# Heads 4 to 7 of an RG-LRU input projection in three one-pass products, with a ring of 12 weight slots

## Chip, cores and metric

One Trainium2 chip, eight cores, one launch. Every core reads the same weights from memory on its own and computes the 128 positions that it owns. The time is that of the device in microseconds (us), of the slowest of the eight cores; runs of one kernel are compared by their median.

## What is computed

A decoder trunk of two layers, width 1024, 1024 positions, in float32. Each layer starts with an RMS norm that is scaled and shifted by a modulation computed from the condition c. Cut to what matters here:

```
mod = silu(c) @ mod_w[layer] + mod_b[layer]          # shift, scale, gate
h = rmsnorm(x, norm_g[layer]) * (1 + scale) + shift
# layer 0
xa, ga, gb_post, gc_pre, v, gb = split(h @ w_in)      # 8 heads of 128 channels each
ya = rg_lru(causal_dwconv(xa, conv_w, conv_b), ...)   # two gates, then a scan over positions
yb = gb_post * causal_dwconv(gc_pre * v, sc_conv_w)
x = x + gate * (concat(ya * silu(ga), yb * silu(gb)) @ w_out)
# layer 1: v, g = split(h @ w_in); windowed means of v, a grouped product, * silu(g), @ w_out
# last: rmsnorm(x)
```

## The kernel before

Channels lie on the partitions, positions along the row. The scan needs the past, so the part `xa` of layer 0 is computed for a window of S = 1024 positions on every core; all other projections only for the last TN = 143 (or ZN = 145) positions of it.

**PE's order** is written out by hand. `first_heads` makes xa of heads 0 to 2. Heads 3 to 7 (i = 0 to 4 in the code) are made by `head_step`: one step is one block of 128 input channels, two products 128x512 in plain float32; eight steps make a head. The first ten steps run in a row, the others one by one between the products of the loop over j (heads 0 to 7). An iteration j of PE is: token_unit gc, step, v, step, ga, step, gbp, gate product, step, gate product, gb, step. After 40 steps, with j = 5, the steps are used up. Then come `layer0_out` (units out0, 16 of them), the units pv and pg of layer 1, grp, and `project` (units out1).

**Weights** come through a ring of RING = 19 slots of 512 KB. `weight_units` gives the order of the units; SP issues one DMA for each, in that order, and ahead of unit n it waits until unit n - RING is used: by PE (`unit_full`), or by DVE for units of a modulation (`mod_used`). A late modulation is one pass of DVE over such a unit (`late_modulation`): 8 of them give one of four vectors: gate of layer 0, scale of layer 1, shift of layer 1, gate of layer 1, 32 in all. Before, four stand in each of the iterations j = 0 to 5 (`LATE_AT`), and eight between the pv units. The weights of heads 3 to 7 have three slots of their own (`xr`), whose loads stand in SP's order as well.

**DVE's iteration** j begins with `gate_b(j-1)`, which reads the psum bank of the unit gb of j-1 and frees it (`gb_done`), then `gated_input(j-1)`, and ends with the late modulations. The bank of gb(j-1) is the one that PE needs for v(j). **ACT's iteration** ends with SIGB (a sigmoid of gb), the first tap of the next convolution, an Exp and a Sqrt, each of these two with a load of its table.

**Rounded parts** exist in the last product already: ACT copies a weight unit into a float32r buffer (the rounded part), DVE subtracts to get the rest, and `project` makes three one-pass products (hi by hi, lo by hi, hi by lo) in place of one float32 product.

Line numbers in the rows are those of the kernel before. The names that the steps touch: L984 head_step, L1016 token_unit, L996 gate_product, L1088 layer0_out, L1169 to L1171 project; on DVE L615 a modulation, L737 SGB in gate_b, L709 the scan, L712 what follows it, L826 X1 of layer 0's end; on ACT L507 SIGB, L461 convolve, L515 Exp, L517 Sqrt, L471 keep_head; on SP L357 the ring's DMA.

Of the kernel before, what the change touches and what calls it, by code (L numbers as in the profile page):

```python
# [20 lines left out]
GB = 4  # L21
# [11 lines left out]
QUARTERS = 4  # L33
RING = 19
XR_SLOTS = 3
# [6 lines left out]
MODS = ((0, 2), (1, 1), (1, 0), (1, 2))  # L42
LAST_LATE = (len(MODS) - 1) * KB

LATE_AT = {j: range(4 * min(j, 6), 4 * min(j + 1, 6)) for j in range(HEADS)}
REST = HEADS - AHEADS
# [30 lines left out]
def weight_units():  # L77

    units = [("mod_first", k) for k in range(2 * KB)]
    for j in range(HEADS):  # L80
        units += [("tok", len(KINDS) * j + n) for n in range(4)]
        units += [("mod_late", n) for n in LATE_AT[j]]
        units.append(("tok", len(KINDS) * j + 4))
    units += [("out0", n) for n in range(2 * KB)]
    for n in range(PB):
        units.append(("pv", n))
        if n % 2:
            units.append(("mod_late", LAST_LATE + n // 2))
    units += [("pg", n) for n in range(PB)]
    units += [("grp", n) for n in range(PB // 2)] + [("out1", n) for n in range(2 * KB)]  # L90
    return units


def build(nc, ins, out):
# [21 lines left out]
    with ExitStack() as ctx:  # L116
# [30 lines left out]
        xa_const = sb("xa_const", [P, AHEADS])  # L147
        x_tail = sb("x_tail", [P, KB, TN])
        y0 = sb("y0", [P, 2 * HEADS, TN])
        raw_g = sb("raw_g", [P, G_SLOTS, 2 * P])  # L150
# [13 lines left out]
        with ExitStack() as phase:  # L164
# [11 lines left out]
            SG = sb("SG", [P, GROUPS, HALF], F32, phase)  # L176
        bufs = sb("bufs", [P, XA_SLOTS * XW + 5 * S])
        h = sb("h", [P, KB, S])
# [8 lines left out]
        XA = [bufs[:, n * XW:n * XW + LEAD + S] for n in range(XA_SLOTS)]  # L187
        XC, R, A, G = [buf(0), buf(1)], buf(2), A_[:, :], [buf(3), buf(4)]
        M = [M_[:, n, :] for n in range(2)]
# [3 lines left out]

        X1T, final_row, X2 = A, rstd_row, M[1]
        SIGG = flat(SQ1)[:, 0:2 * HALF].rearrange("p (a b) -> p a b", a=2)
# [34 lines left out]
        normed = sem("normed")  # L230
        h_ready = sem("h_ready")
        unit_full = sem("unit_full")
        first_used = sem("first_used")
# [81 lines left out]
        def released(unit):  # L315
# [3 lines left out]
            return unit_full, FULL[unit]  # L319

        def xr_landed(i):
            return xr_in[i % XR_SLOTS], 16 * (i // XR_SLOTS + 1)
# [15 lines left out]
        def _(sp):  # L338
# [13 lines left out]
            for n, unit in enumerate(UNITS):  # L352
                kind, at = unit
                if n >= RING:
                    sp.wait_ge(*released(UNITS[n - RING]))
                width = ins[kind].shape[2]
                sp.dma_start(slot(unit)[:, 0:width], ins[kind][at]).then_inc(slot_in[n % RING], 16)  # L357
                if kind == "mod_first" and at < KB:
                    sp.dma_start(h[:, at, :], ins["x"][at]).then_inc(x_in[at], 16)  # L359
                if kind == "mod_first" and at < KB and at % 2 == 0:  # L360
                    q = at // 2
                    sp.dma_start(flat(w_first[:, 2 * q:2 * q + 2, :]), ins["xa_first"][q]).then_inc(first_in[q], 16)
                if unit == ("mod_first", 2 * KB - 1):
                    xr_load(0)
                    sp.dma_start(masks[:, :], ins["masks"]).then_inc(masks_in, 16)
                    gate_load(0)
                    gate_load(1)
                if kind == "tok" and at % len(KINDS) == 3:
                    j = at // len(KINDS)
                    if j + 2 < HEADS:  # L370
                        gate_load(j + 2)
                    if j + 1 < REST:
                        xr_load(j + 1)
                if unit == ("tok", len(KINDS) * HEADS - 1):
                    sp.wait_ge(normed, KB)
                    sp.dma_start(final_row[:, :], ins["final_row"]).then_inc(rows2_in, 16)
# [26 lines left out]
        def _(act):  # L403
# [37 lines left out]
            for k in range(KB):  # L441
# [32 lines left out]
            convolve(0)  # L474
            keep_head(0)

            for j in range(HEADS):
# [98 lines left out]
        def _(dve):  # L576
# [211 lines left out]
            normalise(KB - 1)  # L788
            keep_xa(2)
            dve.wait_ge(masks_in, 16)  # L790
            edges(0)

            for j in range(HEADS):
# [22 lines left out]
                for n in LATE_AT[j]:  # L816
                    late_modulation(n)
            gate_b(HEADS - 1)
# [37 lines left out]
            for n, g in enumerate(GORDER):  # L856
                for k in (2 * n, 2 * n + 1):
                    late_modulation(LAST_LATE + k)
                values = V[:, GB * g:GB * (g + 1), :]
# [73 lines left out]
        def _(pe):  # L933
# [34 lines left out]
            def head_step():  # L968

                i, k = divmod(steps_made[0], KB)  # L970
                steps_made[0] += 1
                if i >= REST:
                    return
                if k == 0:
                    pe.wait_ge(*xr_landed(i))
                    if i > 1:
                        pe.wait_ge(xa_set, AHEADS + i)
                    else:
                        pe.wait_ge(*((const_kept, 1) if i else (row_kept, 1)))
                if i == 0:  # L980
                    pe.wait_ge(h_ready, k + 1)
                for half in range(2):
                    cols = slice(half * HALF, (half + 1) * HALF)
                    ins_ = nc.tensor.matmul(psum[:, REST_BANK[i > 0] + half, :], xr[:, i % XR_SLOTS, k * P:(k + 1) * P], h[:, k, cols],  # L984
                                            start=k == 0, stop=k == KB - 1)
                if k == KB - 1:
                    ins_.then_inc(xa_full, 1)
# [21 lines left out]
            def token_unit(kind, j):  # L1009

                unit = tok(kind, j)
                bank = token_bank((kind, j))
                pe.wait_ge(*landed(unit))
                n = ZN if kind in ("gc", "v") else TN
                for k in range(KB):
                    ins_ = nc.tensor.matmul(psum[:, bank, 0:n], slot(unit)[:, k * P:(k + 1) * P],  # L1016
                                            h[:, k, S - n:], start=k == 0, stop=k == KB - 1)
                ins_.then_inc(unit_full, 1)
# [258 lines left out]
```

## Time and profile before

| | us |
|---|---|
| median of 3 runs | 384.35 (384.1 to 385.03) |
| the profiled execution, its own time | 383.66 |
| its span on the slowest core, core 3 | 381.8 |
| spans of the eight cores | 380.1 to 381.8 |
| PE busy (matmul) | 369.2, 97% of the span |
| DVE busy | 250.6, 66% |
| ACT busy | 167.4, 44% |
| moved by DMA | 95.62 MB, mean 250 GB/s |

The rows come from one profiled execution on the slowest core; time 0 is its first instruction. A float32 product is recorded as two matmuls, a product of rounded parts as one. Busy time of PE says that it was never waiting, not that it ran at its peak. The page shows the chain of work that ended last; where a row of it starts at the end of the row before, nothing was waited for.

### The profile page before, as it was taken

The numbers are of one execution on the slowest core, as the hardware profiler recorded it, in microseconds if no ns is written. First come the engines' busy times: TensorE is split into PE (matmuls) and PEld (weight loads), VectorE is DVE, ScalarE is ACT, GpSimd is POOL, SyncE is SP. The second block draws the span as 40 slices with busy tenths as digits, with TensorE's granted clock in tenths as the row PEclk, the third lists the DMA queues.
The fourth block names the chain that finished last, engine by engine and source line by source line (L and its number), as shares of the span: only waits on it lengthen the run. The fifth ranks groups of instructions, "written<-read, shape, count | busy, mean of one in ns | idle before, by whom it ended". The sixth has DMA issues, their size and how long they took to land.

```text
span 381.8 us, 5419 instructions; the slowest of 8 cores (380.1 to 381.8 us)
## 1 busy us (share of the span) xinstructions
PE 369.2 (97%) x2132; PEld 284.4 (74%) x2132; DVE 250.6 (66%) x453; ACT 167.4 (44%) x193; POOL 1.1 (0%) x13
## 2 busy tenths in 40 slices
PE   8999899999999999999999899999999999999992
PEld 8644445557576767766675778999999999999772
DVE  2677999015679597878879599641258852087863
ACT  4465327420563709265472868801151101072851
POOL 1000000000000000000000000000000000000000
PEclk9999999999999999999999999999999999999998
DMA  7999999985196886939896867389739999999101
GB/s 209 319 339 341 343 297 338 337 305 185 49 284 232 245 321 157 344 88 305 258 298 207 253 212 221 112 235 348 265 133 325 334 333 342 324 330 319 76 0 55
DMA packets 27528, 95.62 MB, mean 250 GB/s; under 512 B 3056, under 2 KB 4208, under 8 KB 27504
## 3 DMA queue, kind: packets, MB, share of 16 engines
q1 hardware_dynamic: 27504, 95.29, 76.9%
q8 instruction: 17, 0.28, 0.3%
q14 instruction: 7, 0.06, 0.1%
HBM read 94.75 MB, written 0.52 MB: 250 GB/s over the span
## 4 chain that ended last, share of the span: by engine, by line
PE 81%; DVE 6%; SPq 5%; DMA 5%; ACT 1%; issue 1%; ACTq 0%
PE psum L1016 21%; PE psum L984 18%; PE psum L1088 8%; PE psum L1129 8%; PE psum L1138 7%; PE psum L996 7%; DMA h<-in_x 5%; PE psum L1152 4%; SPq L357 2%; DVE ring L615 2%; PE psum L1171 2%; PE psum L1170 2%; PE psum L1169 2%; SPq L359 2%; DVE h L644 2%; PE psum L962 1%
## 5 line engine op out<-in xcount | busy, mean ns | idle before, releaser
L1016 PEld LDWEIGHTS psum<-h,ring 128*128 128x128 f32 x640 | 82.7, 190 | 17.2 <-issue 15.3
L1016 PE MATMUL psum<-h,ring 128*128 128x143 f32 (+1 forms) x640 | 83.8, 286 | 1.1 <-ACT bufs L471 1.1
L984 PE MATMUL psum<-h,xr 128*128 128x512 f32 x160 | 74.3, 593 | 0.1
L615 DVE SCALAR_TENSOR_TENSOR ring<-ring,c_row 128x1024 f32<-128x1024 f32 x48 | 56.5, 1220 | 5.8 <-DMA ring<-in_mod_first 5.7
L984 PEld LDWEIGHTS psum<-h,xr 128*128 128x128 f32 x160 | 28.5, 190 | 25.6 <-issue 25.6
L943 PE MATMUL psum<-h,w_first 128*128 128x512 f32 x96 | 41.7, 592 | 0.0
L943 PEld LDWEIGHTS psum<-h,w_first 128*128 128x128 f32 x96 | 18.1, 190 | 22.0 <-issue 21.5
L1088 PE MATMUL psum<-y,ring 128*128 128x143 f32 x256 | 32.3, 284 | 0.0
L1088 PEld LDWEIGHTS psum<-y,ring 128*128 128x128 f32 x256 | 31.8, 189 | 0.0
L675 DVE SCALAR_TENSOR_TENSOR bufs<-bufs,params 128x1024 f32<-128x1024 f32 x24 | 30.8, 1282 | 0.6
L1129 PE MATMUL psum<-H,ring 128*128 128x143 f32 (+3 forms) x256 | 30.1, 279 | 0.7 <-ACT H L527 0.7
L1129 PEld LDWEIGHTS psum<-H,ring 128*128 128x128 f32 x256 | 29.9, 190 | 0.9 <-issue 0.9
L996 PE MATMUL psum<-bufs,raw_g 128*128 128x512 f32 x64 | 29.7, 592 | 0.0
L1138 PE MATMUL psum<-H,ring 128*128 128x128 f32 x256 | 28.7, 275 | 0.0
L1138 PEld LDWEIGHTS psum<-H,ring 128*128 128x128 f32 x256 | 28.7, 192 | 0.0
L882 DVE TENSOR_TENSOR ring_lo<-ring,w_hi 128x1024 fp32r<-128x1024 f32 x16 | 19.1, 1222 | 12.0 <-ACT w_hi L547 11.8
L547 ACT ACTIVATE w_hi<-ring 128x1024 fp32r<-128x1024 f32 x16 | 16.8, 1057 | 16.6 <-DMA ring<-in_out 12.8
L492 ACT ACTIVATE bufs<-psum,params 128x1024 f32<-128x1024 f32 x8 | 8.9, 1114 | 30.1 <-PE psum L996 30.1
L996 PEld LDWEIGHTS psum<-bufs,raw_g 128*128 128x128 f32 x64 | 11.6, 190 | 11.5 <-issue 11.5
L709 DVE TENSOR_TENSOR_SCAN M<-A,bufs 128x1024 f32<-128x1024 f32 x8 | 18.3, 2291 | 0.3
L717 DVE COPY GC<-psum 128x145 f32<-128x145 f32 x8 | 2.5, 310 | 21.4 <-PE psum L1016 21.4
L826 DVE SCALAR_TENSOR_TENSOR X<-psum,gate,x_tail 128x143 f32<-128x143 f32 x8 | 2.9, 367 | 19.1 <-PE psum L1088 19.1
(132 smaller groups left out, 416.1 us busy)
## 6 DMA issues: line engine op xcount, KB each, us to landing
ring<-in_tok SPq DMA_DIRECT2D x40, 512.0 KB, 10.6
ring<-in_mod_late SPq DMA_DIRECT2D x32, 512.0 KB, 8.6
ring<-in_out SPq DMA_DIRECT2D x32, 512.0 KB, 10.6
ring<-in_mod_first SPq DMA_DIRECT2D x16, 512.0 KB, 18.1
ring<-in_pv SPq DMA_DIRECT2D x16, 512.0 KB, 6.9
ring<-in_pg SPq DMA_DIRECT2D x16, 512.0 KB, 11.4
h<-in_x SPq DMA_DIRECT2D x8, 512.0 KB, 17.1
ring<-in_grp SPq DMA_DIRECT2D x8, 512.0 KB, 15.1
```

The costliest lines, as they stand in the source:

```text
L547: nc.scalar.activation(w_hi[:, n % HI_SLOTS, :], slot(("out1", n)), ACT.Copy).then_inc(w_hi_ready, 1)
L615: nc.vector.scalar_tensor_tensor(out=slot(unit), in0=slot(unit), scalar=1.0, in1=c_row[:, :], op0=ALU.mult, op1=ALU.mult, accum_out=mods[: ...
L675: nc.vector.scalar_tensor_tensor(out=XC[i % 2], in0=XA[i % XA_SLOTS][:, LEAD - back:LEAD - back + S], scalar=par("conv_w", (LEAD - back) * ...
L709: nc.vector.tensor_tensor_scan(H[i % 2], A, u, 0.0, ALU.mult, ALU.add).then_inc(scan_done, 1)
L882: nc.vector.tensor_tensor(rest_of(("out1", n)), slot(("out1", n)), w_hi[:, n % HI_SLOTS, :].bitcast(F32), ALU.subtract)\
L943: ins_ = nc.tensor.matmul(psum[:, 2 * head + half, :], w_first[:, k, head * P:(head + 1) * P], h[:, k, cols], start=k == 0, stop=k == KB - 1)
L984: ins_ = nc.tensor.matmul(psum[:, REST_BANK[i > 0] + half, :], xr[:, i % XR_SLOTS, k * P:(k + 1) * P], h[:, k, cols], start=k == 0, stop=k ...
L996: ins_ = nc.tensor.matmul(psum[:, 2 + 2 * which + half, :], raw_g[:, i % G_SLOTS, at], XC[i % 2][:, cols], start=True, stop=True)
L1016: ins_ = nc.tensor.matmul(psum[:, bank, 0:n], slot(unit)[:, k * P:(k + 1) * P], h[:, k, S - n:], start=k == 0, stop=k == KB - 1)
L1088: ins_ = nc.tensor.matmul(psum[:, OUT_BANK[m], 0:TN], slot(("out0", n))[:, k * P:(k + 1) * P], y0[:, (1 - part) * HEADS + k, :], start=(pa ...
L1129: ins_ = nc.tensor.matmul(psum[:, n % 8, 0:TN - before], slot(unit)[:, k * P:(k + 1) * P], H1[:, k, before:], start=k == 0, stop=k == KB - 1)
L1138: ins_ = nc.tensor.matmul(psum[:, n, m * P:(m + 1) * P], slot(unit)[:, k * P:(k + 1) * P], H1[:, k, HALO:], start=(m, k) == (0, 0), stop=k ...
```

## The change

1. `head_step` for heads 4 to 7 (i = 1 to 4) takes h and the weights in two rounded parts, `h_hi`, `h_lo` and `xw_hi`, `xw_lo`, and makes three float32r products for each float32 one. Head 3 stays in float32.
2. ACT makes h_hi: blocks 0 to 3 after the shift of h, 4 to 7 after `keep_head(0)`. DVE makes h_lo, and a copy of the last 145 columns of h (`h_tail`, read by the token units), since h_lo is laid over h.
3. The weights' parts: `round_head(i)` on ACT and `head_rest(i)` on DVE. Head 4's stand ahead of the loop; those of heads 5, 6 and 7 at the end of the iterations j = 0, 1 and 2 of both engines. They lie in `w_hi`.
4. RING is 12 in place of 19. G moves into `gate_row` and `rstd_row`; `final_row` goes into `c_row` and is loaded late. The loads of `xr` stand one iteration earlier.
5. Late modulations: three per iteration (j = 0 to 5), eight (`OUT_LATE`) on DVE after the last scan and ahead of X1, with their units between out0 1 to 8, and six (`PV_LATE`) between the pv units.

```diff
-RING = 19
+RING = 12
...
-LATE_AT = {j: range(4 * min(j, 6), 4 * min(j + 1, 6)) for j in range(HEADS)}
+LATE_AT = {j: range(3 * min(j, 6), 3 * min(j + 1, 6)) for j in range(HEADS)}
+OUT_LATE = range(18, 26)
+PV_LATE = range(26, 32)
...
-    units += [("out0", n) for n in range(2 * KB)]
+    for n in range(2 * KB):
+        units.append(("out0", n))
+        if n in range(1, 1 + len(OUT_LATE)):
+            units.append(("mod_late", OUT_LATE[n - 1]))
...
+            def round_head(i):
+
+                act.wait_ge(*xr_landed(i))
+                if i > XR_SLOTS:
+                    act.wait_ge(xa_full, AHEADS + i - XR_SLOTS + 1)
+                nc.scalar.activation(xw_hi(i), xr[:, i % XR_SLOTS, :], ACT.Copy).then_inc(xw_hi_ready, 1)
...
+                if j + 2 < REST:
+                    round_head(j + 2)
...
+            def h_rest(k):
+
+                dve.wait_ge(h_hi_ready, k + 1)
+                dve.wait_ge(*((h_used, k + 1) if k < KB - 1 else (xa_full, AHEADS + 1)))
+                dve.wait_ge(h_tail_kept, k + 1)
+                nc.vector.tensor_tensor(h_lo[:, k, :], h[:, k, :], h_hi[:, k, :].bitcast(F32), ALU.subtract)\
+                  .then_inc(h_lo_ready, 1)
+
+            def head_rest(i):
+
+                dve.wait_ge(xw_hi_ready, i)
+                nc.vector.tensor_tensor(xw_lo(i), xr[:, i % XR_SLOTS, :], xw_hi(i).bitcast(F32), ALU.subtract)\
+                  .then_inc(xw_lo_ready, 1)
...
                 for n in LATE_AT[j]:
                     late_modulation(n)
+                if j + 2 < REST:
+                    head_rest(j + 2)
             gate_b(HEADS - 1)
...
             recur(HEADS - 1)
+            for n in OUT_LATE:
+                late_modulation(n)
...
+                    nc.tensor.matmul(bank, xw_hi(i)[:, at], h_hi[:, k, cols], start=k == 0, stop=False)
+                    nc.tensor.matmul(bank, xw_hi(i)[:, at], h_lo[:, k, cols], start=False, stop=False)
+                    ins_ = nc.tensor.matmul(bank, xw_lo(i)[:, at], h_hi[:, k, cols], start=False, stop=k == KB - 1)
```

DVE's order at the end of iteration j = 0, before:

```order
86 L615 SCALAR_TENSOR_TENSOR ring,mods<-ring,c_row 128x1024 [waits slot_in2]
87 L615 SCALAR_TENSOR_TENSOR ring,mods<-ring,c_row 128x1024 [waits slot_in3]
88 L615 SCALAR_TENSOR_TENSOR ring,mods<-ring,c_row 128x1024 [waits slot_in4]
89 L737 TENSOR_TENSOR SGB<-psum,SIGB 128x143 [waits sigb_ready]
91 L694 TENSOR_TENSOR bufs<-bufs 128x1024 [waits tap_done,i_ready,yb_ready]
```

and in the changed kernel (L655 is a modulation, L846 `head_rest`, L777 SGB in `gate_b`):

```order
90 L655 SCALAR_TENSOR_TENSOR ring,mods<-ring,c_row 128x1024 [waits slot_in8]
91 L655 SCALAR_TENSOR_TENSOR ring,mods<-ring,c_row 128x1024 [waits slot_in9]
92 L655 SCALAR_TENSOR_TENSOR ring,mods<-ring,c_row 128x1024 [waits slot_in10]
93 L846 TENSOR_TENSOR w_hi<-xr,w_hi 128x1024 [waits xw_hi_ready]
94 L777 TENSOR_TENSOR SGB<-psum,SIGB 128x143 [waits sigb_ready]
```

The fourth modulation has gone, and `head_rest` stands between the modulations and SGB, with a wait for ACT.

ACT's order at the same place, of the changed kernel (L545 SIGB, L497 convolve, L553 Exp, L555 Sqrt, L478 `round_head`, L507 `keep_head`); before, it was the same without L478:

```order
38 L545 ACTIVATE SIGB<-psum 128x143 [waits unit_full]
39 L497 ACTIVATE bufs<-bufs,params 128x1024 [waits edges_set]
40 L553 ACT_TABLE_LOAD
41 L553 ACTIVATE A<-bufs,c 128x1024
42 L555 ACT_TABLE_LOAD
43 L555 ACTIVATE M<-M,cst 128x1024 [waits th_ready]
44 L478 ACTIVATE w_hi<-xr 128x1024 [waits xr_in2]
45 L507 ACTIVATE bufs<-psum 128x1024 [waits conv0_ready,tap_done,xa_full]
```

`round_head` is the last but one piece of the iteration, behind Exp and Sqrt.

PE's order at the start of iteration j = 1, of the changed kernel (L1098 token_unit, here gc and v; L1061 to L1063 the three products of a step):

```order
101 L1098 MATMUL psum<-h_tail,ring 128x145 [waits slot_in0,scg_ready]
102 L1098 MATMUL psum<-h_tail,ring 128x145 x7
103 L1061 MATMUL psum<-h_hi,w_hi 128x512 [waits h_lo_ready]
...
109 L1098 MATMUL psum<-h_tail,ring 128x145 [waits slot_in1,gb_done]
110 L1098 MATMUL psum<-h_tail,ring 128x145 x7
111 L1061 MATMUL psum<-h_hi,w_hi 128x512 [waits xa_set,xw_lo_ready]
```

The unit v waits for gb_done as before; the step behind it, the first of head 5, now waits for `head_rest(2)`.

SP's order around the units out0 5 to 11, of the changed kernel:

```order
73 L377 DMA ring<-in_mod_late 128x1024 [waits unit_full]
74 L377 DMA ring<-in_out0 128x1024 [waits unit_full]
75 L377 DMA ring<-in_mod_late 128x1024 [waits mod_used]
76 L377 DMA ring<-in_out0 128x1024 [waits unit_full]
77 L377 DMA ring<-in_mod_late 128x1024 [waits mod_used]
78 L377 DMA ring<-in_out0 128x1024 [waits unit_full]
79 L377 DMA ring<-in_out0 128x1024 [waits mod_used]
```

Row 74 is out0 7; row 75 is the unit of modulation 24, which waits for modulation 18, the first of `OUT_LATE`; row 76 is out0 8.

## Rows read from the trace of the kernel before

**Rows 1.** Page, part 1: busy us, share of the span, instructions.

```profile
PE 369.2 (97%) x2132; PEld 284.4 (74%) x2132; DVE 250.6 (66%) x453; ACT 167.4 (44%) x193; POOL 1.1 (0%) x13
```

**Rows 2.** Chain that ended last, in time (start us, us, what): iteration 1 to 2, out1.

```profile
122.94 1.95 PE psum L1016 x16
124.89 1.72 PE psum L984 x4
126.61 1.97 PE psum L1016 x16
...
130.30 1.97 PE psum L1016 x16
...
139.60 1.72 PE psum L996 x4
...
241.64 21.56 PE psum L1088 x176
...
351.04 0.23 PE psum L1169
...
362.24 1.72 PE psum L1031 x4
```

**Rows 3.** Groups of instructions, shapes apart: line engine op, count, busy, mean ns.

```profile
L984 PE MATMUL psum<-h,xr 128*128 128x512 f32 x160 | 74.3, 593 | 0.1
L882 DVE TENSOR_TENSOR ring_lo<-ring,w_hi 128x1024 fp32r<-128x1024 f32 x16 | 19.1, 1222 | 12.0 <-ACT w_hi L547 11.8
L547 ACT ACTIVATE w_hi<-ring 128x1024 fp32r<-128x1024 f32 x16 | 16.8, 1057 | 16.6 <-DMA ring<-in_out 12.8 <-PE psum L1171 3.8
```

**Rows 4.** ACT's timeline at the end of iteration 1 (start us, us, ...).

```profile
124.93 0.29 ACT L507 ACTIVATE SIGB<-psum 128x143 f32<-128x143 f32 x1 [0.83 <-PE psum L1016]
130.12 1.15 ACT L517 ACTIVATE M<-M,cst 128x1024 f32<-128x1024 f32 x1
```

**Rows 5.** DVE's timeline: last modulation of iteration 1, start of the next.

```profile
122.64 1.22 DVE L615 SCALAR_TENSOR_TENSOR ring<-ring,c_row 128x1024 f32<-128x1024 f32 x1
125.32 0.31 DVE L737 TENSOR_TENSOR SGB<-psum,SIGB 128x143 f32<-128x143 f32 x1 [1.26 <-ACT SIGB L507]
```

**Rows 6.** DVE's timeline at the end of layer 0.

```profile
252.26 0.31 DVE L712 TENSOR_TENSOR y<-M,SGA 128x143 f32<-128x143 f32 x1
259.32 0.37 DVE L826 SCALAR_TENSOR_TENSOR X<-psum,gate,x_tail 128x143 f32<-128x143 f32 x1 [6.75 <-PE psum L1088]
```

**Rows 7.** SP's queue in the same stretch (start us, us, issues).

```profile
247.06 0.80 SPq L357 DMA_DIRECT2D ring<-in_pv  x2
247.91 0.43 SPq L357 DMA_DIRECT2D ring<-in_mod_late  x1
249.51 2.29 SPq L357 DMA_DIRECT2D ring<-in_pv  x2
```

**Rows 8.** Issue to landing, last number in us: issues at 247.06, 247.5, 249.5; then core 0's second.

```profile
ring<-in_pv SPq DMA_DIRECT2D x1, 512.0 KB, 5.1
ring<-in_pv SPq DMA_DIRECT2D x1, 512.0 KB, 7.4
ring<-in_pv SPq DMA_DIRECT2D x1, 512.0 KB, 9.5
ring<-in_pv SPq DMA_DIRECT2D x1, 512.0 KB, 6.2
```

**Rows 9.** Windows: length, busy PE, PEld, DVE, ACT, POOL, granted clock, DMA share, GB/s.

```profile
2.00:4.00 2.00, 2.00 (x11) 2.00 (x11) 0.00 (x0) 0.01 (x1) 0.00 (x0) 1.00 0.92 307
8.00:10.00 2.00, 2.00 (x21) 2.00 (x20) 1.75 (x5) 0.18 (x1) 0.00 (x0) 1.00 0.93 299
260.00:270.00 10.00, 10.00 (x84) 10.00 (x83) 1.61 (x5) 1.33 (x5) 0.00 (x0) 1.00 0.92 330
375.00:376.00 1.00, 0.16 (x1) 0.00 (x0) 0.77 (x2) 0.00 (x0) 0.00 (x0) 1.00 0.00 0
378.00:379.00 1.00, 0.00 (x0) 0.00 (x0) 0.66 (x1) 0.69 (x1) 0.00 (x0) 0.89 0.00 0
```

More of the change, by code:

```diff
@@ L148, in build @@
         x_tail = sb("x_tail", [P, KB, TN])
+        h_tail = sb("h_tail", [P, KB, ZN])
         y0 = sb("y0", [P, 2 * HEADS, TN])
@@ L176, in build @@
             SG = sb("SG", [P, GROUPS, HALF], F32, phase)
-        bufs = sb("bufs", [P, XA_SLOTS * XW + 5 * S])
+        bufs = sb("bufs", [P, XA_SLOTS * XW + 3 * S])
+        h_hi = sb("h_hi", [P, KB, S], F32R)
+        with ExitStack() as rounded:
+            h_lo = sb("h_lo", [P, KB, S], F32R, rounded)
         h = sb("h", [P, KB, S])
@@ L445, in _, with round_h @@
                   .then_inc(h_ready, 1)
+            def round_h(k):
+                act.wait_ge(h_ready, k + 1)
+                nc.scalar.activation(h_hi[:, k, :], h[:, k, :], ACT.Copy).then_inc(h_hi_ready, 1)
+            def round_head(i):
[3 more added lines that the diff above has]
+                nc.scalar.activation(xw_hi(i), xr[:, i % XR_SLOTS, :], ACT.Copy).then_inc(xw_hi_ready, 1)
+            for k in range(GB):
+                round_h(k)
             act.wait_ge(const_full, 1)
+            round_head(1)
             nc.scalar.activation(xa_const[:, :], psum[:, 0, 0:AHEADS * P:P], ACT.Copy).then_inc(const_kept, 1)
@@ L475, in _ @@
             keep_head(0)
+            for k in range(GB, KB):
+                round_h(k)
             for j in range(HEADS):
@@ L789, in _, with keep_h_tail @@
             keep_xa(2)
+            def keep_h_tail(k):
+                dve.wait_ge(h_ready, k + 1)
+                nc.vector.tensor_copy(h_tail[:, k, :], h[:, k, Z0:]).then_inc(h_tail_kept, 1)
+            def h_rest(k):
[8 more added lines that the diff above has]
+                  .then_inc(xw_lo_ready, 1)
+            for k in range(KB):
+                keep_h_tail(k)
+            for k in range(GB):
+                h_rest(k)
+            head_rest(1)
             dve.wait_ge(masks_in, 16)
             edges(0)
+            for k in range(GB, KB):
+                h_rest(k)
             for j in range(HEADS):
@@ L973, in head_step @@
                     return
-                if k == 0:
+                if k == 0 and not i:
                     pe.wait_ge(*xr_landed(i))
[L976 to L980, printed above, removed]
+                    pe.wait_ge(row_kept, 1)
+                elif k == 0:
+                    pe.wait_ge(xw_lo_ready, i)
+                    pe.wait_ge(*((xa_set, AHEADS + i) if i > 1 else (const_kept, 1)))
+                if not i:
                     pe.wait_ge(h_ready, k + 1)
+                elif i == 1:
+                    pe.wait_ge(h_lo_ready, k + 1)
+                at = slice(k * P, (k + 1) * P)
                 for half in range(2):
                     cols = slice(half * HALF, (half + 1) * HALF)
-                    ins_ = nc.tensor.matmul(psum[:, REST_BANK[i > 0] + half, :], xr[:, i % XR_SLOTS, k * P:(k + 1) * P], h[:, k, cols],
-                                            start=k == 0, stop=k == KB - 1)
+                    bank = psum[:, REST_BANK[i > 0] + half, :]
+                    if not i:
+                        ins_ = nc.tensor.matmul(bank, xr[:, 0, at], h[:, k, cols], start=k == 0, stop=k == KB - 1)
+                        continue
+                    nc.tensor.matmul(bank, xw_hi(i)[:, at], h_hi[:, k, cols], start=k == 0, stop=False)
+                    nc.tensor.matmul(bank, xw_hi(i)[:, at], h_lo[:, k, cols], start=False, stop=False)
+                    ins_ = nc.tensor.matmul(bank, xw_lo(i)[:, at], h_hi[:, k, cols], start=False, stop=k == KB - 1)
+                if not i and k < KB - 1:
+                    ins_.then_inc(h_used, 1)
                 if k == KB - 1:
@@ L1012, in token_unit @@
                 bank = token_bank((kind, j))
+                if unit[1] == 0:
+                    pe.wait_ge(h_tail_kept, KB)
                 pe.wait_ge(*landed(unit))
```

34 lines of the change are left out of this document (22 added, 12 removed).

## The prediction, made before the changed kernel ran

> **What bounds the kernel now.** I read the page's first part, then the chain that ended last, then PE's neighbours in time. PE is busy for 369.2 of 381.8 us [rows 1], and in the chain the pieces of PE follow each other without a gap: unit gb, step, unit gc, step, unit v of two iterations start at 122.94, 124.89, 126.61 and 130.30, each where the one before ends [rows 2]. So from the head steps to the last product nothing but PE's own work sets the time, and every us of PE taken away counts if no wait takes its place. Waits can come from two sides. DVE starts its iteration with SGB at 125.32, and PE starts the unit v that needs the bank freed by it at 130.30 [rows 5, 2]: some 4.7 us of cover. At the end of layer 0 the last piece of DVE's scan (L712) starts at 252.26 and X1 only at 259.32, after a wait of 6.75 us for PE [rows 6].
>
> **Part 1: the steps get cheaper.** A step of L984 takes 1.72 us on the path [rows 2]; its four matmul records are 593 ns each, pipelined [rows 3]. The same size in one-pass products stands in the last product: 48 of them from 351.04 to 362.24 [rows 2], so 11.20 / 48 = 0.233 us each with their weight loads. A new step has six: 6 x 0.233 = 1.40 us, 0.32 less. There are 32 such steps (heads 4 to 7): 32 x 0.32 = 10.1 us less, all on the path. In the last product rounded and plain products follow each other too (project, then the plain L1031 at 362.24, 1.72 us for 4 records like any other), and nothing is lost at the change of kind, so I add nothing for it. Bounds: if it cost 0.1 us at each of some 60 changes, 6 us of the gain would go; the row shows 0.
>
> **Part 2: h in two parts.** ACT makes eight copies of 1.06 us and DVE eight subtractions of 1.22 us [rows 3], DVE also eight short copies, and one of each for head 4's weights. They fall into a stretch where PE works off ten steps in a row and both engines mostly wait. Worked forward from the same rates: the first four blocks and head 4's weights are ready some 4 us before PE's first new step, and block k = 4, made after keep_head(0), some 8 us before its step. Cost 0; if this cover were gone, PE would wait up to the 1.2 us of one subtraction.
>
> **Part 3: head_rest stands ahead of gate_b.** This is the largest term. In the iterations j = 0, 1, 2 DVE waits in head_rest for round_head, which ACT does after Sqrt; behind it on DVE stand SGB and with it gb_done, for which PE's unit v of the next iteration waits. In iteration 1 of before the unit gb starts on PE at 122.94; SIGB starts at 124.93 and Sqrt ends at 130.12 + 1.15 = 131.27, 8.3 us after the start of gb [rows 2, 4]. Then 1.06 for round_head, 1.22 for head_rest, 0.31 for SGB [rows 3, 5], and 0.1 for the semaphores: gb_done comes 11.0 us after the start of gb. PE comes to unit v after gb, a step, gc, a step: 1.95 + 1.40 + 1.97 + 1.40 = 6.7 us. PE stands still for 4.3 us, in each of three iterations: 12.9 us. It doesn't catch up, since in between PE is what everything waits for: from v to the next gb it needs v, gc's three followers, four units' worth of steps and two gate products (1.97 + 1.95 + 1.95, 4 x 1.40, 2 x 1.72 of L996 [rows 2]), 14.9 minus the last step 1.40 = 13.5 us, and DVE, which starts behind gb_done at the same time, has its bank-freeing pieces done 1 to 3 us ahead of each use. An iteration with the stall is 13.5 + 11.0 = 24.5 us against 22.1 before. After j = 2 DVE has no head_rest left and PE runs free at 20.2 us per iteration. Bounds of the stall: 3.6 us (if round_head and SGB start in the shadow of the piece ahead, as pipelined pieces here do by 0.1 to 0.2 each) and 4.8 (a late semaphore at each of three steps). Three fewer modulations, one in each of these iterations, give nothing: DVE has already done the last of them at 122.64 + 1.22, ahead of SIGB [rows 5, 4], and then waits. So steps and stalls come to -10.1 + 12.9 = +2.8 us.
>
> **Part 4: the ring of 12.** Inside the loop a unit is asked for 12 units ahead, an iteration and a half, 30 us; landings take 5 to 10 us [rows 8]; covered. In layer 0's last product it isn't. The unit of modulation 24 takes the slot of modulation 18, which DVE does only after the last scan (252.57 in before's time [rows 6]) plus 1.22 us, so SP stands until 253.8, and behind it in SP's order stand out0 8 to 15. PE, with 11 units in 21.56 us [rows 2], 1.96 each, starts out0 8 at 241.64 + 8 x 1.96 = 257.3. What lands when a burst starts on an idle queue is shown at 247.06: first unit after 5.1 us, second at 247.5 + 7.4 = 254.9 (7.8 after the start), fourth at 249.5 + 9.5 = 259.0 (11.9 after) [rows 7, 8]. In the new order the second is out0 8, the third modulation 25, the fourth out0 9: 253.8 + 7.8 = 261.6, a stall of 4.3 us; out0 9 at 265.7 against 261.6 + 1.96 = 263.6, another 2.1. Together 6.4 us. A core where the second unit took 6.2 us [rows 8] has 3 us by the same sum. Units then land at 0.524 MB / 330 GB/s = 1.6 us [rows 9], and PE takes 1.96 and more, so it stops there. I take 5 us, nearer to the slowest core's. DVE's eight modulations, 8 x 1.15 = 9.2 us, end some 2 us after X1's old start, but PE needs X1's squares only after out0 10: cost 0. In the units pv DVE and the ring have one unit of modulation fewer per stretch; I find up to 2 us of further stall only if units land at 1.9 us each. The last product's weights are asked for later (their slots come free from pg 12 on), and by 5 us per landing the rests are ready just ahead of PE: 0, at most 2.
>
> **Part 5: the clock.** The stalls are the first in this kernel in which PE stands for over 4 us. At the end of the run PE does its last product until 375.16, and the granted clock is still full from 377 and falls within 378 to 379 (0.89 of full over it) [rows 9]: 3.6 us after, and up to 5 on other cores. So some of the four stalls (three of 4.3, one of 4.3) will bring 1.2 GHz on some core, and one such start is shown: at 2 to 4 us 11 matmuls in 2 us, at 8 to 10 us 21 [rows 9], about 5 us at half rate, so some 2 to 2.5 us lost. The granted-clock column itself doesn't show that start. I count one fall on the slowest core: +2 us.
> The Trainium skill, TensorE: Matmul & The Clock Gate, "Why this matters for your kernels", advises against idle gaps between bursts of matmuls since the clock falls to its lower level; by that rule every one of the four stalls would cost a fall, which is the rival below.
>
> **The sum**: -10.1 + 12.9 + 5 + 2 = +9.8. On the profiled execution's own 383.66 us (span 381.8 and 1.9 around it) that is 393.5. The median of the three runs is 0.7 above that execution; I stay at 393.5 for the median too, as my rounding in part 3 is rather high (a running sum from the first step gives +2.5 there).
>
> **Rivals.**
> 1. *The clock falls in all four stalls*, each 2.3 us: 384 - 10.1 + 12.9 + 5 + 9.2 = 401. For it: the stalls are longer than the shortest delay seen (3.6). Against it: other cores kept the clock for longer. 0.12.
> 2. *The stalls come, the ring's doesn't*, because DVE runs earlier at the end than PE and first landings take under 5 us: 384 + 2.8 + 1 = 388. 0.13.
> 3. *Faster*: gb_done doesn't bind. If ACT reached round_head early enough (at least 4.3 us earlier than now, so before Exp and not behind Sqrt), the steps' gain would stand against the ring's loss: 384 - 10.1 + 5 = 379. What decides is round_head's place in ACT's row; order and waits put it behind Sqrt, so 0.05.
> 4. *The change doesn't do what it says*: products of rounded parts between plain ones take no less than these (1.72 a step): 384 + 11.5 (stalls of 3.8) + 7 = 402. The last product speaks against it. 0.03.
> 5. *A limit on all cores' dense work*: window 260 to 270 has PE busy all the time at a granted clock of 1.00 [rows 9]. A fall to 0.81 over the 290 us of PE-bound work would cost 290 x (1 / 0.81 - 1) = 68 us, 460 in all. 0.01. The Trainium skill, TensorE: Matmul & The Clock Gate, "Part 1", tells of such a limit at 13/16 once three cores of a die run dense matmuls; eight cores run them here at full clock, so the trace doesn't agree.
>
> **How the numbers follow.** My forecast has 0.66, rivals 0.12, 0.13, 0.05, 0.03 and 0.01. Its own range is 389.5 (ring 3, no fall, stalls of 4.0) to 398 (ring 6.4, two falls, 1 to 2 us in pv or the last product). With rival 2 taken in it reaches down to 388, and up to 399.5 for a part of rival 1. A measurement here tells 0.3%, 1.2 us, from no change. Faster by more than that: 0.05; within it, 383.2 to 385.5: 0.03 (ring and clock costing nothing, stalls of 3.4); slower: 0.92.
>
> **What would show each step right or wrong.** The chain should show new steps of 1.40 us (six matmuls). PE should wait for DVE's SGB ahead of the units v of j = 1, 2, 3, once each, about 4.3 us, and nowhere else in the loop; DVE should wait some 9 us for ACT in head_rest three times. PE should wait for the DMA of out0 8 and out0 9. Windows after the stalls would show matmuls at half rate if the clock fell. I would be wrong if head_rest got its data in time, if PE had no wait for gb_done, or if the stalls were made up for later in the loop.

## The result, and the profile after

The changed kernel took 413.25 us (median; the undisturbed runs 412.34 to 413.27) against 384.24 us before: a ratio of 1.074, with a 95% interval of 1.0716 to 1.0756. It is 29 us slower; the forecast was 393.5 with a range to 399.5. Here and below executions are left out in which one die or both ran at a lower granted clock and the time came out 10 to 16 per cent longer, whatever the kernel; in four experiments this held for a whole first series, and their labels that end in `_again` are the second series.

In the profiled execution the span is 411.5 us on core 4 (the cores 403.4 to 411.5), against 381.8. The page's first part of the changed kernel answers to [rows 1]:

```profile
PE 373.2 (91%) x2196; PEld 308.0 (75%) x2196; DVE 264.8 (64%) x473; ACT 178.4 (43%) x205; POOL 1.1 (0%) x13
```

PE should have lost 10 us of work, and its busy time grew by 4. Its waits, from the changed kernel's view of waits (engine, out, line, releaser: us in total, times, longest us):

```profile
DVE w_hi L846 <- ACT w_hi L478: 28.7, 3, 10.4
...
PE psum L1098 <- DVE SGB L777: 12.7, 3, 4.5
...
PE psum L1251 <- DVE Y_lo L959: 8.3, 1, 8.3
...
PE psum L1170 <- DMA ring<-in_out: 4.0, 1, 4.0
```

None of the three PE waits existed before: 12.7 in the loop, 4.0 in layer 0's product, 8.3 ahead of the last product. Together 25.0 us. The chain that ended last shows them in their places (start us, us, what):

```profile
83.65 1.98 PE psum L1098 x16
...
87.03 1.99 PE psum L1098 x16
...
107.72 1.15 ACT M L555
108.87 0.95 ACT w_hi L478
109.85 1.23 DVE w_hi L846
111.35 4.23 PE psum L1098 x16
...
227.78 8.14 PE psum L1098 x64
...
265.50 1.16 DVE ring L655 x2
266.67 0.33 SPq L377
267.04 7.21 DMA ring<-in_out
274.30 3.88 PE psum L1170 x16
...
297.23 30.10 PE psum L1211 x256
327.34 28.59 PE psum L1220 x256
...
359.53 14.08 DMA ring<-in_out
373.63 1.07 ACT w_hi L587
...
377.68 0.70 DVE Y_lo L959
378.52 0.76 PE psum L1251
```

The same marks in the chain of the kernel before are the first unit gc, the unit v behind it, the unit gc of j = 6, pv, pg and the last product's first matmul:

```profile
82.71 1.97 PE psum L1016 x16
...
86.40 1.97 PE psum L1016 x16
...
214.94 8.11 PE psum L1016 x64
...
278.05 30.11 PE psum L1129 x256
308.16 28.59 PE psum L1138 x256
...
351.04 0.23 PE psum L1169
```

In the chain of after, 111.35 is a unit v of 4.23 us where a unit takes 1.97, and at 274.30 a unit of layer 0's product takes 3.88: **after each wait PE runs at half rate for a while**, and that is why its busy time grew. Windows of one us around the first wait (columns as in [rows 9]; the granted clock is the third number from the end):

```profile
109.00:110.00 1.00, 0.00 (x0) 0.00 (x0) 0.15 (x1) 1.00 (x2) 0.00 (x0) 1.00 0.76 307
110.00:111.00 1.00, 0.00 (x0) 0.00 (x0) 1.00 (x2) 0.98 (x2) 0.00 (x0) 0.74 1.03 410
111.00:112.00 1.00, 0.65 (x3) 0.65 (x4) 0.86 (x4) 1.00 (x1) 0.00 (x0) 0.50 0.65 266
...
116.00:117.00 1.00, 1.00 (x4) 0.80 (x3) 0.93 (x2) 0.00 (x0) 0.00 (x0) 0.50 0.60 94
117.00:118.00 1.00, 1.00 (x6) 0.83 (x5) 0.93 (x5) 0.00 (x0) 0.00 (x0) 0.85 0.82 319
118.00:119.00 1.00, 1.00 (x11) 1.00 (x10) 1.00 (x1) 0.00 (x0) 0.00 (x0) 1.00 0.31 119
```

The clock falls to 0.50, 1.2 GHz, while PE stands, and comes back to 2.4 GHz some 6 us after PE has started again. From that v to the next unit (ga) are 6.30 us in PE's timeline (111.35 to 117.65); at full clock it is 1.98 + 1.40 = 3.38, so one fall costs 2.9 us here. By the same sum the 24 falls in the loop, three on each core, cost 1.6 to 3.0 us.

The whole account, from PE's times in both traces (core 4 after, core 3 before), with what the prediction had:

| | found | predicted |
|---|---|---|
| up to the first unit gc (83.65 against 82.71) | +0.9 | 0 |
| loop, steps in three products | about -9.3 (30 of the 32 steps) | -10.1 (all 32) |
| loop, three waits for SGB, 4.08 + 4.07 + 4.51 | +12.7 | +12.9 |
| layer 0's product, wait for out0 8 | +4.0 | +5 |
| last product, wait for its rests | +8.3 | 0, at most 2 |
| low clock after these five waits, 2.9 + 2.9 + 2.7 + 2.2 + 2.2 | +12.9 | +2 |
| sum (span 411.5 - 381.8 = 29.7) | +29.5 | +9.8 |

The loop as a whole grew from 132.2 us (82.71 to 214.94) to 144.1 (83.65 to 227.78); its steps' row is what remains of that without the waits and the low clock, and not a measurement by itself. The last two falls are remainders too: from out0 0 to pv PE takes 42.8 us against 36.6, 4.0 of it the wait, and from the last product's first matmul to the end 33.0 against 30.8. pv, pg and grp, where PE has no product that the change touches, kept their lengths.

### The profile page after: what moved, and what is told of

It reads as the page before. It is cut to its first block, busy times and chain, and to the rows that moved or that the text cites. A ratio compares the mean times of both kernels' runs of the same rounds, so it can differ in the third digit from the quotient of the medians.

```text
span 411.5 us, 5589 instructions; the slowest of 8 cores (403.4 to 411.5 us)
## 1 busy us (share of the span) xinstructions
PE 373.2 (91%) x2196; PEld 308.0 (75%) x2196; DVE 264.8 (64%) x473; ACT 178.4 (43%) x205; POOL 1.1 (0%) x13
## 4 chain that ended last, share of the span: by engine, by line
PE 67%; DMA 10%; ACT 8%; DVE 7%; SPq 5%; issue 3%; ACTq 0%; DVEq 0%
PE psum L1098 19%; PE psum L1211 7%; PE psum L1220 7%; PE psum L1076 6%; DMA ring<-in_out 5%; DMA h<-in_x 5%; PE psum L1170 4%; PE psum L1061 3%; PE psum L1062 3%; PE psum L1063 3%; PE psum L1059 3%; SPq L377 2%; PE psum L1251 2%; PE psum L1252 2%; PE psum L1253 2%
## 5 line engine op out<-in xcount | busy, mean ns | idle before, releaser
L1098 PEld LDWEIGHTS psum<-h_tail,ring 128*128 128x128 f32 x640 | 88.3, 200 | 21.2 <-DVE SGB L777 14.0
L1098 PE MATMUL psum<-h_tail,ring 128*128 128x143 f32 (+1 forms) x640 | 90.4, 298 | 13.8 <-DVE SGB L777 12.7
L655 DVE SCALAR_TENSOR_TENSOR ring<-ring,c_row 128x1024 f32<-128x1024 f32 x48 | 56.8, 1219 | 5.2 <-DMA ring<-in_mod_first 2.8
L1170 PE MATMUL psum<-y,ring 128*128 128x143 f32 x256 | 34.5, 294 | 4.0 <-DMA ring<-in_out 4.0
L1170 PEld LDWEIGHTS psum<-y,ring 128*128 128x128 f32 x256 | 33.6, 198 | 4.5 <-DMA ring<-in_out 4.5
L1013 PEld LDWEIGHTS psum<-h,w_first 128*128 128x128 f32 x96 | 18.1, 190 | 22.6 <-issue 21.8
L1061 PE MATMUL psum<-h_hi,w_hi 128*128 128x512 f32 x64 | 31.7, 496 | 0.0
L715 DVE SCALAR_TENSOR_TENSOR bufs<-bufs,params 128x1024 f32<-128x1024 f32 x24 | 30.8, 1281 | 0.6
L1076 PE MATMUL psum<-bufs,raw_g 128*128 128x512 f32 x64 | 29.7, 592 | 0.0
L1220 PE MATMUL psum<-H,ring 128*128 128x128 f32 x256 | 28.7, 275 | 0.0
L1220 PEld LDWEIGHTS psum<-H,ring 128*128 128x128 f32 x256 | 28.7, 192 | 0.0
L587 ACT ACTIVATE w_hi<-ring 128x1024 fp32r<-128x1024 f32 x16 | 16.4, 1052 | 27.7 <-DMA ring<-in_out 25.1
L1062 PE MATMUL psum<-h_lo,w_hi 128*128 128x512 f32 x64 | 26.1, 408 | 0.0
L1063 PE MATMUL psum<-h_hi,w_hi 128*128 128x512 f32 x64 | 26.0, 406 | 0.0
L846 DVE TENSOR_TENSOR w_hi<-xr,w_hi 128x1024 fp32r<-128x1024 f32 x4 | 4.9, 1224 | 28.7 <-ACT w_hi L478 28.7
L1251 PE MATMUL psum<-w_hi,Y_hi 128*128 128x512 f32 x32 | 14.0, 438 | 8.3 <-DVE Y_lo L959 8.3
## 6 DMA issues: line engine op xcount, KB each, us to landing
ring<-in_grp SPq DMA_DIRECT2D x8, 512.0 KB, 13.8
```

Of the source, the lines that this page charges most:

```text
L655: nc.vector.scalar_tensor_tensor(out=slot(unit), in0=slot(unit), scalar=1.0, in1=c_row[:, :], op0=ALU.mult, op1=ALU.mult, accum_out=mods[: ...
L715: nc.vector.scalar_tensor_tensor(out=XC[i % 2], in0=XA[i % XA_SLOTS][:, LEAD - back:LEAD - back + S], scalar=par("conv_w", (LEAD - back) * ...
L1013: ins_ = nc.tensor.matmul(psum[:, 2 * head + half, :], w_first[:, k, head * P:(head + 1) * P], h[:, k, cols], start=k == 0, stop=k == KB - 1)
L1061: nc.tensor.matmul(bank, xw_hi(i)[:, at], h_hi[:, k, cols], start=k == 0, stop=False)
L1062: nc.tensor.matmul(bank, xw_hi(i)[:, at], h_lo[:, k, cols], start=False, stop=False)
L1063: ins_ = nc.tensor.matmul(bank, xw_lo(i)[:, at], h_hi[:, k, cols], start=False, stop=k == KB - 1)
```

## The experiments

Every kernel was timed in three rounds beside the kernel before on the same chip. Theories: **A**, the loop's waits come from where `round_head` and `head_rest` stand. **B**, each wait of 4 us and more costs its own length and a fall of the clock. **C**, the ring of 12 alone brings the out0 and last-product waits because units are asked for later. **D**, formed on the way: the last product's weights are late because the DMA has a backlog by then.

### Another place for the weights' parts in the loop

```diff
                 nc.scalar.activation(SIGA[:, :], psum[:, TBANK["ga", j], 0:TN], ACT.Sigmoid).then_inc(siga_ready, 1)
+                if j + 2 < REST:
+                    round_head(j + 2)
...
                 nc.scalar.activation(M[j % 2], M[j % 2], ACT.Sqrt, bias=cst[:, 1:2]).then_inc(m_ready, 1)
-                if j + 2 < REST:
-                    round_head(j + 2)
...
+                if j + 2 < REST:
+                    head_rest(j + 2)
                 for n in LATE_AT[j]:
                     late_modulation(n)
-                if j + 2 < REST:
-                    head_rest(j + 2)
```

> The changed kernel, with round_head moved on ACT to just behind SIGA of the same iteration, and head_rest on DVE to just ahead of the late modulations. Theory S (DVE's wait in head_rest holds gb_done back, and each stall of PE also lets the clock fall): the three waits of PE for SGB (12.7 us in the trace) go, and the slow matmuls behind them (8.5 us) go with them: 413.2 - 21.2 = 392 us. Rival R (the loop is slow for another reason, such as the rounded products or the ring): the waits move elsewhere and the time stays above 405.

Measured: 390.56 us, 22.7 less than the changed kernel; ratio to before 1.018 (1.0156 to 1.0197). PE has no wait for SGB any more, only one of 0.68 us for ACT's `keep_head`. Its largest idle times from 225 us on (timeline of PE; the number in brackets is the wait):

```profile
249.00 2.23 PE L1170 MATMUL psum<-y,ring 128*128 128x143 f32 x16 [1.96 <-DMA ring<-in_out]
253.11 2.23 PE L1170 MATMUL psum<-y,ring 128*128 128x143 f32 x16 [1.89 <-DMA ring<-in_out]
...
354.77 0.76 PE L1251 MATMUL psum<-w_hi,Y_hi 128*128 128x512 f32 x1 [8.85 <-DVE Y_lo L959]
```

The three waits (12.7) and their falls (8.5) make 21.2 of the 22.7; 1.5 are over. In this trace layer 0's product waits in three pieces of at most 2.0 us, 4.4 in all, and the granted clock stays at 1.00 over 225 to 280, so the fall there (2.2) is gone as well. That this makes up the rest is likely and not shown: other cores of the same run have one wait of 3.6 to 3.7 us there, with a fall. Theory A holds: the operations are the same, only two of them moved. The 8.85 us ahead of the last product are untouched by it.

### Keeping PE busy while it waits

```diff
                 token_unit("gc", j)
                 head_step()
+                if 1 <= j <= 3:
+                    pe.wait_ge(r_ready, j)
+                    for _ in range(16):
+                        nc.tensor.matmul(psum[:, 2, 0:P], ones[:, :], ones[:, :], start=True, stop=True)
                 token_unit("v", j)
```

> The changed kernel, with 16 products of ones by ones (128x128 float32, 3.6 us in all, into a bank that is written over later) on PE ahead of the unit v of the iterations 1, 2 and 3, where PE waits for gb_done. Theory C (the slow matmuls behind each stall are the granted clock, which falls since PE stands): the wait stays, the work behind it runs at full rate: 413.2 - 8.5 = 404.7 us, between 404 and 407. Rival (the slowness comes from what runs beside, DVE, ACT or DMA catching up): 413 to 414.

Measured: 403.12 us, 10.1 less; ratio to before 1.050 (1.0477 to 1.0528). DVE's SGB comes no earlier, PE only does something useless until then. Timeline of PE at the first wait:

```profile
104.78 2.96 PE L1145 MATMUL psum<-ones 128*128 128x128 f32 x25
108.25 2.25 PE L1098 MATMUL psum<-h_tail,ring 128*128 128x145 f32 x16 [0.52 <-DVE SGB L777]
```

and a window around it (columns as in [rows 9], the granted clock 1.00):

```profile
105.00:120.00 15.00, 14.48 (x95) 12.59 (x94) 12.80 (x21) 5.25 (x6) 0.00 (x0) 1.00 0.50 176
```

The unit v takes 2.25 us as recorded, against 4.23 behind an idle wait. The low clock behind the three waits, 8.5 us in the account, is most of the 10.1 that vanish. In this trace the clock doesn't fall in layer 0's product either (1.00 over 225 to 290, waits of 1.16 and 2.81 us). Theory B holds for waits of 4 us and more.

### The ring of 12 by itself, in the kernel before

```diff
-RING = 19
+RING = 12
```

> The kernel before with RING = 12 alone. Theory D (fewer slots put DMA behind at the end, so that the last product's weights land late; but most of it comes from SP being held by modulation 18): about 3 us for the last product, 387 us, 385 to 390, no wait for out0 8. Rival 1 (12 slots alone cost all that the changed kernel lost behind the loop, 4 + 8 us and the clock): 398 or more. Rival 2 (12 slots cost nothing): 384.

Measured: 394.48 us; ratio 1.029 (1.025 to 1.0324). The expectation missed: it had about 3 us for the last product and 387 us in all. PE's timeline, in which three waits of 0.25 to 1.18 us for units of pv and pg go before:

```profile
361.27 0.77 PE L1169 MATMUL psum<-w_hi,Y_hi 128*128 128x512 f32 x1 [7.91 <-DVE Y_lo L889]
```

One number changed in the kernel before brings a wait of 7.91 us where the changed kernel has 8.30, and the clock falls behind it (0.68 over 355 to 371). There is no wait for out0 8: that one comes from `OUT_LATE`, as predicted.

### The old places of the late modulations

```diff
-LATE_AT = {j: range(3 * min(j, 6), 3 * min(j + 1, 6)) for j in range(HEADS)}
-OUT_LATE = range(18, 26)
-PV_LATE = range(26, 32)
+LATE_AT = {j: range(4 * min(j, 6), 4 * min(j + 1, 6)) for j in range(HEADS)}
+OUT_LATE = range(24, 24)
+PV_LATE = range(24, 32)
```

In the changed kernel:

> The changed kernel with the late modulations as before: four per iteration, none behind the last scan, eight between the pv units; ring of 12. Theory D: the wait for out0 8 (4.0 us and 2.0 us of low clock) goes, and the last product's wait of 8.3 us shrinks to about 3; the stalls of the loop stay: 413.2 - 6 - 5.5 = 401.7 us, 399 to 403. Rival (the ring's size, not the place of the modulations): 411 to 414.

Measured: 407.91 us, 5.3 less; ratio to before 1.062 (1.0602 to 1.0646). The wait for out0 8 is gone, the three loop waits have the same 4.08, 4.14 and 4.51, and 8.8 us ahead of the last product remain, of which I had expected most to go.

The same edit on top of the first experiment (parts moved in the loop, modulations in the old places):

> The first experiment's kernel (round_head and head_rest moved) with the late modulations as before: four per iteration, none behind the last scan, eight between the pv units. Theory D (out0 8 is late only since SP is held by modulation 18; the last product is late since DMA has too little lead when the pv units start, whatever holds SP): the waits in layer 0's product go (about 5 us, as between the changed kernel and the fourth experiment), the last product's wait of 8 to 9 us stays: 385 us, 384 to 387. Rival (both waits come from modulation 18): 377.

Measured: 388.15 us; ratio 1.011 (1.0074 to 1.0139). No wait in layer 0's product, but 1.42 and 0.91 us for units of pv and pg and again 8.26 ahead of the last product. The cheaper steps show in the start of layer 0's product, at 232.33 against 241.48 before, but they do not cover that.

### The late places with the old ring

The kernel before with its 19 slots and the plain heads, and `LATE_AT`, `OUT_LATE`, `PV_LATE` and the order of units of the changed kernel:

```diff
-LATE_AT = {j: range(4 * min(j, 6), 4 * min(j + 1, 6)) for j in range(HEADS)}
+LATE_AT = {j: range(3 * min(j, 6), 3 * min(j + 1, 6)) for j in range(HEADS)}
+OUT_LATE = range(18, 26)
+PV_LATE = range(26, 32)
```

> The kernel before, ring of 19, with the changed kernel's places of the late modulations (three per iteration, eight behind the last scan, six between the pv units). Theory: DVE's eight modulations end 2 us after X1's old start and PE doesn't notice; SP has 19 slots and isn't held: 383.5 us as before, 383 to 385. Rival (the place itself costs, by X1 or the scale and shift being late): 386 to 390.

Measured: 388.83 us; ratio 1.011 (1.0076 to 1.0144), where I expected no loss. PE's timeline has one new wait:

```profile
354.41 0.77 PE L1175 MATMUL psum<-w_hi,Y_hi 128*128 128x512 f32 x1 [3.24 <-DVE Y_lo L895]
```

Moving six modulations out of the loop to behind it is not free even with 19 slots: 14 units of 512 KB instead of 8 then go through the DMA in the stretch that ends with the last product, and the weights of that product take 19.4 us to land instead of 13.8 (the table below). No other new wait of PE stands behind the loop.

### Half the bytes for pg

On top of the first experiment the DMA of each pg unit brings only its first half, so layer 1's gate is computed partly from what the slot held before.

```diff
-                width = ins[kind].shape[2]
-                sp.dma_start(slot(unit)[:, 0:width], ins[kind][at]).then_inc(slot_in[n % RING], 16)
+                width = ins[kind].shape[2] // (2 if kind == "pg" else 1)
+                sp.dma_start(slot(unit)[:, 0:width], ins[kind][at][:, 0:width]).then_inc(slot_in[n % RING], 16)
```

> The first experiment's kernel with each of the 16 pg units moved by half (512 of 1024 columns; PE reads what the slot held, so the gate of layer 1 is computed from other numbers): 4 MB less DMA ahead of the last product at the same requests and slots. Theory D (the last product's weights land late since DMA can't keep up from the pv units on): the wait of 8.8 us and the 2.2 us of low clock go: 379.6 us, 378 to 382. Rival (they are asked for too late, 12 units ahead, and DMA's rate doesn't matter): 390 to 391.

Measured: 387.53, 384.55 and 383.25 us; ratio 1.002 (0.9967 to 1.0074), at 384.6 some 6 us less than the first experiment: between the numbers of the two theories. Slots come free at the same times as there, only the bytes went. PE's waits on the slowest core:

```profile
PE psum L1170 <- DMA ring<-in_out: 6.5, 2, 3.3
...
PE psum L1251 <- DVE Y_lo L959: 2.0, 1, 2.0
```

Ahead of the last product 2.0 us are left of 8.85. What held the total up is 6.5 us in layer 0's product on this core with a fall of the clock (0.50 over 259 to 262), ahead of any pg unit; core 4 has 2.8 us there and no fall. That wait varies from core to core and is not what the edit is about.

### All late modulations into and ahead of the loop

On top of the first experiment: the 32 modulations stand where the DMA and DVE have room, five of them ahead of the loop, none behind it.

```diff
+PRE_LATE = range(0, 5)
+LATE_AT = {0: range(5, 9), 1: range(9, 13), 2: range(13, 17), 3: range(17, 22), 4: range(22, 27), 5: range(27, 32), 6: range(32, 32), 7: range(32, 32)}
+OUT_LATE = range(32, 32)
+PV_LATE = range(32, 32)
...
+    units += [("mod_late", n) for n in PRE_LATE]
...
+            for n in PRE_LATE:
+                late_modulation(n)
```

> The same moves of round_head and head_rest, and all 32 late modulations inside or ahead of the loop: five while DVE waits for the second half of h_hi, four in each of the iterations 0 to 2, five in 3 to 5; none behind the last scan, none between the pv units. Theory D (8 units fewer between pv 0 and the last product leave 12 us of DMA time): neither out0 8 nor the last product waits, the clock stays: 390.6 - 4.4 - 8.8 - 2.2 = 375 us, 373 to 378, below the kernel before. Rival (a ring of 12 slots asks too late, whatever is moved): 385 or more.

Measured: 377.65 us; ratio 0.983 (0.9804 to 0.985). **This version beats both kernels**, with the ring still at 12. PE's timeline behind the loop:

```profile
268.81 30.11 PE L1215 MATMUL psum<-H,ring 128*128 128x143 f32 x256 [0.71 <-ACT H L569]
...
344.00 0.47 PE L1255 MATMUL psum<-w_hi,Y_hi 128*128 128x512 f32 x1 [2.19 <-DVE Y_lo L963]
```

The sum goes by the marks: pv starts at 268.81 where it started at 278.05, 9.2 us earlier (10.1 by the steps, less the 0.68 that PE waits for `keep_head`), and the two waits of 2.4 us behind it (2.19 and 0.19) leave 6.8; 384.44 - 377.65 is 6.8.

### Why the last product waits: six traces side by side

PE comes to the last product 43.0 us after the first matmul of pg (308.0 to 351.04 before). By then DVE must have made the rests of six weight units, then Y and its rest. When the weights are asked for, and when they land:

| kernel | slots | units behind out0 0 that are modulations | out1 0 asked, after pg's start | median landing of out1 | first w_hi, after pg's start | wait |
|---|---|---|---|---|---|---|
| before | 19 | 8 | 10.9 | 13.8 | 25.6 | 0 |
| old ring, new places | 19 | 14 | 13.8 | 19.4 | 33.1 | 3.24 |
| ring of 12 alone | 12 | 8 | 24.9 | 13.3 | 39.2 | 7.91 |
| changed | 12 | 14 | 23.4 | 13.9 | 37.5 | 8.30 |
| half bytes for pg | 12 | 14 | 23.4 | 7.4 | 30.9 | 2.01 |
| all modulations early | 12 | 0 | 23.4 | 7.7 | 31.3 | 2.19 |

SP's issues of these weights, first of the kernel before, then of the changed one:

```profile
318.91 27.13 SPq L357 DMA_DIRECT2D ring<-in_out  x16
...
350.59 19.98 SPq L377 DMA_DIRECT2D ring<-in_out  x12
```

The landing times are the last number of such rows (issue to landing, us); the kernel before, its issues between 318.5 and 347:

```profile
ring<-in_out SPq DMA_DIRECT2D x16, 512.0 KB, 13.8
```

the changed kernel, between 350 and 372:

```profile
ring<-in_out SPq DMA_DIRECT2D x12, 512.0 KB, 13.9
```

and the version with all modulations early, between 300 and 340:

```profile
ring<-in_out SPq DMA_DIRECT2D x10, 512.0 KB, 7.7
```

Both things count. The ring of 12 moves the request by 12.5 us, seven units of pg at 1.79 us each (28.59 us for 16), and costs about 2 us when the landing takes 7 to 8. The backlog of the DMA adds another 6. Between 14 and 8 units of modulations it makes little difference (8.30 and 7.91 us with 12 slots); the wait shrinks only where the DMA gets free time. That is plain in windows over the 43 us of pg and grp: in the changed kernel

```profile
327.00:370.00 43.00, 43.00 (x388) 43.00 (x386) 9.58 (x27) 5.61 (x8) 0.00 (x0) 1.00 1.00 329
```

the DMA is busy all the time (1.00) at 329 GB/s and cannot catch up, and with half the bytes for pg

```profile
310.00:352.00 42.00, 42.00 (x378) 42.00 (x378) 15.12 (x35) 8.58 (x11) 0.00 (x0) 1.00 0.85 259
```

it has room. The kernel before had the same busy DMA there (1.01, 335 GB/s over 308 to 351), but 19 slots let SP ask early enough.

## Why the prediction was wrong

The sign was right and the size was not: 29 us instead of 9.8. By its steps:

**Part 1, the steps at 1.40 us: right.** In the changed kernel's timeline the products of a step stand 0.23 us apart (105.93 to 106.87 for four of them), unit gc plus step take 3.38 us (83.65 to 87.03) where it was 3.69 (82.71 to 86.40), and nothing is lost at a change of kind.

**Part 2, h in two parts at no cost: right as far as can be seen.** The +0.9 us of the account compares the slowest cores of two executions. In the timelines the first unit gc starts at 80.8 to 82.6 us on the eight cores before, at 81.3 to 83.5 in the changed kernel, and at 80.8 to 81.6 in the first experiment, which has the same work up to there. So the 0.9 is what cores and executions differ by.

**Part 3, the stall in three iterations: right, in place and size.** 12.9 predicted, 12.7 found (the 22.1 us given for an iteration of before are 21.8 by its chain, and nothing hangs on them); DVE waits 28.7 us in `head_rest` in three, against some 9 each. Moving the two operations takes the waits away (the first experiment). Rival 3 named the condition for that (round_head ahead of Exp), and the experiment is that case; its 379 us were not reached, since the last product's wait and its fall stood in no part of the sum.

**Part 4, out0 8: right** (4.0 found, 5 predicted). The second wait that it named, for out0 9, isn't there on the slowest core. The wait goes when `OUT_LATE` goes.

**Part 4, "The last product's weights are asked for later ... 0, at most 2": wrong, by 6 to 8 us.** The step took "5 us per landing", a landing on an idle queue as in [rows 8]. The same profile has the 16 issues of just these weights with a median of 13.8 us, with the DMA at 335 GB/s around them. Two more rows of that profile are the sixth copy on ACT and the first rest of Y:

```profile
342.19 1.06 ACT L547 ACTIVATE w_hi<-ring 128x1024 fp32r<-128x1024 f32 x1 [0.21 <-DMA ring<-in_out]
...
346.23 0.69 DVE L889 TENSOR_TENSOR Y_lo<-Y,Y_hi 128x512 fp32r<-128x512 f32 x1 [0.70 <-ACT Y_hi L560]
```

By these rows: asked 12.5 us later with the same landing, the sixth copy starts 12.5 us later, at 46.7 us after pg's start instead of 34.2 (342.19 less 308.0), and 4.7 us of ACT's and DVE's pieces follow (342.19 to 346.92): 51.4 against the 43.0 at which PE is there, a wait of 8.4 us. Found: 8.3. It was readable before.

**Part 5, one fall of the clock: wrong, by 10.9 us.** All five waits of 4 us and more brought it. I had the delay of 3.6 us at the end of the run in hand [rows 9], shorter than every one of them, and set it aside because other cores seemed slower to fall (up to 5). Rival 1 had the mechanism: four falls of 2.3 us; found were falls of 2.9, 2.9, 2.7, 2.2 and 2.2. The rule of the Trainium skill (TensorE: Matmul & The Clock Gate, "Why this matters for your kernels"), that idle gaps between bursts of matmuls bring the clock down, agrees with the trace in all five. The filler experiment shows that the low clock comes from the gap and not from the products: 10.1 us came back with DVE as late as before.

**Why both together matter:** with the last product's wait and all falls in, the sum is -10.1 + 12.9 + 5 + 8.4 + 5 x 2.3 = +27.7, 411.4 us on the profiled run's own time, against 413.24 measured. Neither of the two missing terms alone would do: 8.4 or 9.5 us on top of 393.5 stay below 404.

Open: why a wait for a unit of layer 0's product is 4.0 us on one core and 1.4 to 3.8 on others; why a fall of the clock costs 1.6 us on one core and 3.0 on another; and whether the fall that is missing in layer 0's product is all of the 1.5 us by which the first experiment beats its account.

## What to carry to other kernels

Before a prefetch ring is made shorter, read how long transfers of that very stretch take to land and whether the DMA has idle time there: a landing from an idle stretch says nothing of one behind a backlog, and each unit of lead that is lost is lost by the consumer's time per unit. Work that needs bytes but no particular moment (here 32 modulations) belongs where the DMA has room, not where it already runs at 330 GB/s. And a stall of PE of 4 us and more was paid here with its length and, each time, a fall of the clock on top, 2.2 to 2.9 us on the slowest core; below 4 us the fall came in some cases only; here two small operations put elsewhere on ACT and DVE were worth 22.7 us, twice what the cheaper products save.

## What the runs showed of the hardware

- Behind every wait of PE of 4 us and more, 98 of them on the eight cores of all traces here, the granted clock was low. Between 2 and 3.8 us the length alone didn't decide it. Behind a wait of 2.17 us (old ring, new places, core 3) it was low:

```profile
353.63 0.77 PE L1175 MATMUL psum<-w_hi,Y_hi 128*128 128x512 f32 x1 [2.17 <-DVE Y_lo L895]
...
354.00:356.00 2.00, 2.00 (x6) 1.52 (x6) 1.30 (x5) 0.63 (x1) 0.00 (x0) 0.50 1.00 311
```

and behind one of 3.32 us (half bytes for pg, core 5) it was not:

```profile
253.63 2.23 PE L1170 MATMUL psum<-y,ring 128*128 128x143 f32 x16 [3.32 <-DMA ring<-in_out]
...
254.00:255.00 1.00, 1.00 (x11) 1.00 (x10) 0.00 (x0) 0.00 (x0) 0.00 (x0) 1.00 0.99 356
```

Nor was it behind 2.19 us with all modulations early (1.00 over 344 to 348).

- Useless products of 128x128 during the wait held the clock at 1.00 (105 to 120 in the filler kernel), and the kernel was 10.1 us faster with them.
- The same 512 KB unit takes 5.1 us to land as the first after an idle stretch [rows 8], 7.4 to 7.7 with some room, 13.3 to 13.9 with the DMA busy all the time at 329 to 335 GB/s, and 19.4 with 19 slots and 14 modulations behind out0 0. At 329 GB/s 13.9 us are 4.6 MB, some nine units, by an estimate from these two numbers: behind a saturated DMA a unit waits for those that were asked for before it. Asking earlier need not bring it earlier by as much: with 14 modulations the 19 slots ask 9.6 us earlier than the 12 (13.8 against 23.4), and the first copy starts 4.4 us earlier (33.1 against 37.5).
